# Interleaving the value, gate and branch products with the attention heads in one hand-written order

## The chip, the cores and the metric

The kernel runs on all 8 cores of one Trainium2 chip as one program. Its time is the device time in microseconds of the slowest core, as the median over executions. TensorE does the matrix products, VectorE and ScalarE and GpSimd work on tiles beside it, and SyncE (and to a small part ScalarE) issues the transfers.

## The reference, cut to what matters

One layer of a streaming encoder: a gated feed-forward half step, a mixing step, a second feed-forward half step, final norm. Only the mixing step is touched. On each core there is a context of 1024 prompt rows, of which the last 128 are the core's own, and one running stream of 16 sample rows with a cache of 1024 past rows.

```python
xr, gr, q, k, v, fl, ga, gb = jnp.split(h @ p['w_in'], IN_SPLITS, axis=-1)
...
att = attend(q.reshape(heads), k, v, logf).reshape(bsz, t, ATT_W)
z = jax.nn.sigmoid(ga) * (a_out @ p['w_br_rnn']) + jax.nn.sigmoid(gb) * (att @ p['w_br_att'])
x = x + (1 + mod[:, 5][:, None, :]) * (z @ p['w_out'])
```

`a_out` is the gelu of `gr` times the RG-LRU of the convolved `xr`; `attend` is causal attention with forget decay over 16 heads of 64. `xr`, `k` and `v` are needed for all 1040 rows; `gr`, `q`, `ga`, `gb` and everything from `a_out` on only for the 128 own prompt rows and the 16 sample rows.

## The kernel before, in words

Every fp32 operand of a product is split in two fp32r tiles, `hi` (rounded) and `lo` (the rest), and a product is three matmuls, hi·hi + hi·lo + lo·hi (`mm3`, L395 to L397). Weights come as 1 MB blocks `[128, 2048]`: SyncE loads block b into a slot of `w_raw` (two slots until late, then six; `load_w`), ScalarE writes `w_hi`, and GpSimd or VectorE writes `w_lo` (`split_w_hi`, `split_w_lo`; three slots). A raw slot is free as soon as its `w_lo` is written.

Each engine has its own instruction queue, taken in program order; a wait holds everything behind it. The program is written as stages, one after another on every queue:

- **proj**, first part: for i in 0..3 the blocks `xr`, `gr`, `k`, `q` of 256 columns. Meanwhile VectorE does convolution and recurrence. The last block is `q` 3.
- **proj**, second part: for i in 0..3 the blocks `v` (9 jobs: 8 of 128 rows and one of 16, each 24 matmuls of 256 columns), `ga` and `gb` (`mm_own`: the weights stand in the array and the 144 own columns pass, hi and lo at once, 288 + 144 columns per step of k, 32 matmuls for a block). Values go to DRAM as fp32 from ScalarE's queue, 512 KB at a time.
- **mid**: the four `brr` blocks (`w_br_rnn`), the sample rows' attention over the cache (`kc`, `vc` loaded in two groups of 2 MB each), the preparation of queries and keys, the first head's scores.
- **att**: 16 heads. Step h gives out scores of head h, transposes of the probabilities of h−1, values of h−2. Scores, probabilities and their transposed halves have two buffers each. Values are read back for two heads at a time (`vf`) and split by ScalarE and GpSimd.
- **late**: the blocks `bra` (`w_br_att`) and `out` (`w_out`), again with the weights standing; then the third norm. FFN2 follows.

Of the kernel before, what the change touches and what calls it, by code (L numbers as in the profile page):

```python
# [37 lines left out]
CW = 348  # L38
# [11 lines left out]
PROJ_BLOCKS = ([(kind, i) for i in range(4) for kind in ("xr", "gr", "k", "q")] +  # L50
               [(kind, i) for i in range(4) for kind in ("v", "ga", "gb")])
LATE_BLOCKS = [(kind, j) for kind in ("brr", "bra", "out") for j in range(4)]
# [7 lines left out]
B_LATE = B_PROJ + len(PROJ_BLOCKS)  # L60
# [3 lines left out]

B_DEEP = B_LATE + 8
RAW_RING, HALF_RING = 2, 3
RAW_DEEP, HALF_DEEP = 6, 4


def ring_slots(ring, deep):  # L70

    last, uses, slots = [-1] * deep, [0] * deep, []
    for b in range(N_BLOCKS):
        n = min(range(ring if b < B_DEEP else deep), key=lambda m: last[m])
        slots.append((n, uses[n], last[n]))
        last[n], uses[n] = b, uses[n] + 1
    return slots


RAW_SLOT, HALF_SLOT = ring_slots(RAW_RING, RAW_DEEP), ring_slots(HALF_RING, HALF_DEEP)  # L80

LO_ENGINE = ["vector" if b >= B_FFN2 or b >= B_DEEP and b % 2 == 0 or b in (B_LATE, B_LATE + 1, B_LATE + 4) or
             B_PROJ <= b < B_LATE and PROJ_BLOCKS[b - B_PROJ] in (("v", 1), ("v", 2), ("v", 3)) else "gpsimd"
             for b in range(N_BLOCKS)]
# [4 lines left out]
for _n, (_kind, _i) in enumerate(PROJ_BLOCKS):  # L89
    if _kind == "v":  # L90
        _jobs = [(m, 0) for m in range(9)]
    elif _kind == "xr" and _i == 0:
# [8 lines left out]
OWN_KINDS = ("gr", "q", "ga", "gb")  # L101
N_OWN_GPSIMD, N_OWN_VECTOR = (sum(j[1] in kinds for j in PROJ_JOBS) for kinds in (OWN_KINDS[:2], OWN_KINDS[2:]))
# [21 lines left out]
def program(nc, ctx, a, o):  # L124
# [26 lines left out]
    lam_t = [sb(ctx, f"lam_t{n}", [128, KT]) for n in range(3)]  # L151
    pad_mask = sb(ctx, "pad_mask", [H, KT])
    wfl_raw = sb(ctx, "wfl_raw", [128, KT, H])
    wfl_hi = sb(ctx, "wfl_hi", [128, KT, H], F32R)
    wfl_lo = sb(ctx, "wfl_lo", [128, KT, H], F32R)
    conv_out = sb(ctx, "conv_out", [128, KT, 2 * PAD])
    rg_out = sb(ctx, "rg_out", [128, KT, 2])
    aout = sb(ctx, "aout", [128, 2, KT, NO], F32R)
    aout_hi, aout_lo = aout[:, 0], aout[:, 1]

    ffn_frame = ExitStack()
    ADA_RING = 4
    c_rep = sb(ffn_frame, "c_rep", [128, 2, D])
# [110 lines left out]
    for n in range(RAW_RING, RAW_DEEP - 2):  # L274
        w_raw.append(sb(deep_frame, f"w_raw{n}", [128, 2048]))
# [1870 lines left out]
```

## Time and profile before

| | us |
|---|---|
| median of 3 runs | 1614.91 (1612.53 to 1616.66) |
| the profiled execution, its own time | 1615.64 |
| its span on the slowest core (core 1) | 1613.8 |
| spans of the eight cores | 1593.4 to 1613.8 |
| TensorE busy | 1469.8 (91%) |
| VectorE, ScalarE, GpSimd busy | 938.5, 587.7, 520.8 |

All times below are microseconds from the start of the span of core 1. TensorE's column counts matmul records, whose ends are modelled, so a busy share of 1 says that matmuls follow each other and not that they are dense. PEclk is the granted clock as a share of 2.4 GHz: 1.00 is 2.4 GHz, 0.50 is 1.2 GHz. In this program the stretch from 1137.5 (last matmul of `q` 3) to 1461.5 (root of the third norm) holds all that the change touches.

### The profile page before, as it was taken

To read this page: it belongs to the slowest core of one execution; us is meant where nothing else is said; L and a number is where in the kernel's file an instruction comes from. 1 tells how busy PE (TensorE), PEld (TensorE's weight loads), DVE (VectorE), ACT (ScalarE), POOL (GpSimd) and SP (SyncE) were. 2 spreads that over 40 slices of the span, in tenths; PEclk is the share of its full clock that TensorE was granted. 3 is DMA by queue.
4 is the path that set the end of the run, shared out by engine and by line. 5 is a ranking of instruction groups with operands and counts; after the bars stand their busy time and mean duration, and the time that the engine had idled before them with its cause. 6 is when DMAs were issued, how large, how long until landed. Compare 5 with 4: busy or idle time off the path is not lost. (4 is left out here: it accounts for less than half of the span.)

```text
span 1613.8 us, 23705 instructions; the slowest of 8 cores (1593.4 to 1613.8 us)
## 1 busy us (share of the span) xinstructions
PE 1469.8 (91%) x9953; PEld 1385.7 (86%) x9953; DVE 938.5 (58%) x1401; ACT 587.7 (36%) x834; POOL 520.8 (32%) x228
## 2 busy tenths in 40 slices
PE   1396999999999999999998999999999968878997
PEld 0296999999999999999996989999999847776775
DVE  5976475665746666470427747857510346577674
ACT  2451211111111111111124674574533348545554
POOL 3453233232333233232233334334233227540000
PEclk9698999999999999999998999999999979889999
DMA  8714323241322414211100222223335696633872
GB/s 242 232 47 137 105 79 126 73 168 66 118 105 79 146 63 157 105 53 53 53 27 1 65 89 97 97 89 120 97 130 183 197 249 159 234 131 118 275 269 87
DMA packets 59114, 198.49 MB, mean 123 GB/s; under 512 B 5248, under 2 KB 26512, under 8 KB 45312
## 3 DMA queue, kind: packets, MB, share of 16 engines
q1 hardware_dynamic: 51776, 187.27, 35.5%
q10 hardware_dynamic: 7232, 9.71, 1.7%
q8 instruction: 78, 1.28, 0.3%
q14 instruction: 28, 0.23, 0.0%
HBM read 186.11 MB, written 10.86 MB: 122 GB/s over the span
## 5 line engine op out<-in xcount | busy, mean ns | idle before, releaser
L395 PE MATMUL psum<-acts,w_hi 128*128 128x348 f32 (+1 forms) x1440 | 466.8, 324 | 25.1 <-DVE acts L641 23.5
L362 POOL TENSOR_TENSOR w_lo<-w_raw,w_hi 128x2048 fp32r<-128x2048 f32 x65 | 303.0, 4663 | 513.9 <-ACT w_hi L353 513.9
L396 PE MATMUL psum<-acts,w_hi 128*128 128x348 f32 (+1 forms) x1440 | 466.4, 324 | 0.0
L397 PE MATMUL psum<-acts,w_lo 128*128 128x348 f32 (+1 forms) x1440 | 462.9, 321 | 0.0
L353 ACT ACTIVATE w_hi<-w_raw 128x2048 fp32r<-128x2048 f32 x106 | 202.4, 1911 | 305.0 <-PE psum L397 180.8
L395 PEld LDWEIGHTS psum<-acts,w_hi 128*128 128x128 f32 x1440 | 272.5, 189 | 29.8 <-issue 24.8
L511 DVE CUSTOM_DVE_ANT_0 ada_junk<-ada_w,c_rep 128x1024 f32<-128x1024 f32 x168 | 277.0, 1649 | 27.9 <-DMA b_ada<-in_b_ada 12.0
L396 PEld LDWEIGHTS psum<-acts,w_hi 128*128 128x128 f32 x1440 | 272.1, 189 | 1.3 <-issue 0.5
L397 PEld LDWEIGHTS psum<-acts,w_lo 128*128 128x128 f32 x1440 | 272.5, 189 | 0.0
L755 DVE SCALAR_TENSOR_TENSOR x<-psum,mods,x 128x328 f32<-128x328 f32 (+1 forms) x352 | 160.6, 485 | 76.2 <-PE psum L397 76.2
L395 PE MATMUL psum<-u_hi,w_hi 128*128 128x348 f32 (+1 forms) x528 | 173.1, 328 | 16.6 <-POOL u_lo L751 8.6
L740 DVE TENSOR_TENSOR gu<-psum,gu 128x348 f32<-128x348 f32 (+1 forms) x66 | 34.2, 518 | 246.3 <-PE psum L397 162.6
L751 POOL TENSOR_TENSOR u_lo<-gu,u_hi 128x348 fp32r<-128x348 f32 (+1 forms) x66 | 81.6, 1237 | 276.6 <-ACT u_hi L733 276.6
L396 PE MATMUL psum<-u_lo,w_hi 128*128 128x348 f32 (+1 forms) x528 | 170.4, 323 | 0.0
L397 PE MATMUL psum<-u_hi,w_lo 128*128 128x348 f32 (+1 forms) x528 | 170.2, 322 | 0.0
L362 DVE TENSOR_TENSOR w_lo<-w_raw,w_hi 128x2048 fp32r<-128x2048 f32 x41 | 94.0, 2301 | 74.3 <-ACT w_hi L353 74.1
L733 ACT ACTIVATE u_hi<-gu 128x348 fp32r<-128x348 f32 (+1 forms) x66 | 32.6, 495 | 281.8 <-DVE gu L740 281.8
L395 PEld LDWEIGHTS psum<-u_hi,w_hi 128*128 128x128 f32 x528 | 100.3, 190 | 19.1 <-DVE x L755 10.2
L396 PEld LDWEIGHTS psum<-u_lo,w_hi 128*128 128x128 f32 x528 | 100.8, 191 | 0.1
L397 PEld LDWEIGHTS psum<-u_hi,w_lo 128*128 128x128 f32 x528 | 100.2, 190 | 0.0
L395 PE MATMUL psum<-w_hi,acts 128*128 128x256 f32 (+1 forms) x288 | 81.0, 281 | 2.1 <-DVE w_lo L362 2.1
L396 PE MATMUL psum<-w_lo,acts 128*128 128x256 f32 (+1 forms) x288 | 80.6, 280 | 0.0
(285 smaller groups left out, 2221.8 us busy)
## 6 DMA issues: line engine op xcount, KB each, us to landing
w_raw<-in_w_blocks SPq DMA_DIRECT2D x106, 1024.0 KB, 7.2
ada_w<-in_w_ada SPq DMA_DIRECT2D x88, 512.0 KB, 4.3
kf<-k_ctx SPq DMA_DIRECT2D x32, 256.0 KB, 4.5
k_ctx<-st ACTq DMA_DIRECT2D x8, 512.0 KB, 2.7
v_ctx<-st ACTq DMA_DIRECT2D x8, 512.0 KB, 4.4
kc<-in_cache_k SPq DMA_DIRECT2D x4, 1024.0 KB, 11.4
vc<-in_cache_v SPq DMA_DIRECT2D x4, 1024.0 KB, 9.8
vf<-v_ctx SPq DMA_DIRECT2D x8, 512.0 KB, 5.2
```

Source lines behind the costliest of these rows:

```text
L353: eng.activation(w_hi[m][:], w_raw[n][:], ACT.Copy).then_inc(sem("w_hi_done"), 1)
L362: eng.tensor_tensor(w_lo[m][:], w_raw[n][:], w_hi[m][:].bitcast(F32), ALU.subtract).then_inc(sem(f"w_lo_{name}"), 1)
L395: eng.matmul(out, w[0], act[0], start=first, stop=False)
L396: eng.matmul(out, w[0], act[1], start=False, stop=False)
L397: return eng.matmul(out, w[1], act[0], start=False, stop=last)
L511: eng.tensor_tensor_reduce(ada_junk[:], ada_w[n % ADA_RING][:], c_rep[:, s, :], 1.0, 0.0, ALU.mult, ALU.add, mods[:, n // KT, n % KT, s:s ...
L733: eng.activation(ffn_u(t, c)[0], ffn_gu(n, c), ACT.Copy).then_inc(sem("u_hi0"), 1)
L740: eng.tensor_tensor(ffn_gu(n, c), up_bank(n, 1)[:, 0:ffn_width(c)], ffn_gu(n, c), ALU.mult).then_inc(sem("u_done0"), 1)
L751: eng.tensor_tensor(lo, ffn_gu(n, c), hi.bitcast(F32), ALU.subtract).then_inc(sem("u_lo0"), 1)
L755: last = eng.scalar_tensor_tensor(xt[:, d, at], bank[:, local], mods[:, gate, d, s:s + 1], xt[:, d, at], ALU.mult, ALU.add)
```

## The change

The order of work in that stretch is now one list, `MIX`, which every engine walks. The heads' steps stand between value jobs; the gate and `brr` products too; the sample rows' attention comes after the heads, between the `bra` products.

```diff
+MIX = (
+    [("ga", 0), ("ga", 1)] + v_jobs(0, 0, 3) + [("ga", 2)] + v_jobs(0, 3, 6) + [("ga", 3)] + v_jobs(0, 6, 9) +
+    [("prep", 0)] + v_jobs(1, 0, 2) + [("prep", 1)] + v_jobs(1, 2, 3) + [("brr", 0)] + v_jobs(1, 3, 5) + [("prep", 2), ("brr", 1)] +
+    v_jobs(1, 5, 6) + [("prep", 3)] + v_jobs(1, 6, 7) +
+    [("step", 0)] + v_jobs(1, 7, 8) + [("brr", 2), ("step", 1)] + v_jobs(1, 8, 9) +
+    v_jobs(2, 0, 1) + [("step", 2), ("brr", 3)] + v_jobs(2, 1, 3) + [("step", 3)] + v_jobs(2, 3, 5) + [("step", 4)] +
+    v_jobs(2, 5, 7) + [("step", 5)] + v_jobs(2, 7, 9) + [("step", 6)] +
+    v_jobs(3, 0, 2) + [("step", 7)] + v_jobs(3, 2, 4) + [("step", 8)] + v_jobs(3, 4, 6) + [("step", 9)] +
+    v_jobs(3, 6, 8) + [("step", 10)] + v_jobs(3, 8, 9) +
+    [("gb", 0), ("step", 11), ("gb", 1), ("gb", 2), ("step", 12), ("gb", 3)] + [("step", h) for h in range(13, 17)] +
+    [("step", 17), ("scores", 0), ("step", 18), ("bra", 0), ("turn", 0), ("bra", 1), ("scores", 1), ("values", 0), ("bra", 2),
+     ("out_s", 0), ("turn", 1), ("bra", 3), ("values", 1), ("zturn", 0), ("out_s", 1)])
```

Gate, branch and output products are turned round: the 128 own rows stand in the array and 512 weight columns pass (12 matmuls of 512 columns for a block). The 16 sample rows are done in plain fp32 from the raw block, so a raw slot is held until they are through:

```diff
+    def rows_tensor(eng, kind, n):
...
+            last = mm3(eng, rows_bank(kind, n), (hi[:, k, at:at + OWN], lo[:, k, at:at + OWN]), w_cols(b, kk, 0, 512, 512),
+                       k == 0, k == KT - 1)
...
+    def rows_samples(eng, kind, n, values_before):
...
+            for g in range(4):
+                last = eng.matmul(psum[32 * g:32 * g + 32, at:at + 128], act[:, k, :], raw[:, 512 * kk + 128 * g:512 * kk + 128 * g + 128],
...
     def raw_free(eng, b):
 
         wait_w(eng, b)
+        if b in ROW_BLOCKS:
+            eng.wait_ge(sem("rows_sampled"), ROW_BLOCKS.index(b) + 1)
```

There are two raw slots for all blocks up to `bra` 1. The blocks' loads and splits stand at places worked out from the list. Evaluated, for block: load ahead of item, split behind item: `v` 0: `ga` 0, `ga` 0; `ga` 2: `ga` 1, second `v` 0 job; `gb` 2: `gb` 0, step 11; `bra` 1 and `bra` 2: `gb` 3, step 14; `bra` 3, `out` 0, `out` 1: step 16. From `ga` 2 on VectorE writes every `w_lo`; `v` 0's is GpSimd's.

SyncE's queue at the beginning, and around `gb` 3:

```diff
+    def mix_sync(eng):
+        eng.wait_ge(sem("own_summed"), N_OWN)
+        eng.dma_start(q_dram.rearrange("t p q -> p t q"), q_own[:, :, 0:OWN]).then_inc(sem("q_stored"), 16)
+        for at, item in enumerate(MIX):
+            kind = item[0]
+            for b in LOAD_AT:
+                if LOAD_AT[b] == at:
+                    load_w(eng, b)
...
+            elif item == ("gb", 3):
+                acts_free(eng)
+                eng.dma_start(fs_f, fs_dram).then_inc(sem("fs_loaded"), 16)
+                load_cache_k(eng, 0)
+                load_cache_v(eng, 0)
+            elif item == ("scores", 1):
+                load_cache_k(eng, 1)
+            elif item == ("values", 0):
+                load_cache_v(eng, 1)
```

Values are split once, at the value job (ScalarE hi, VectorE lo, from PSUM), and stored hi beside lo by SyncE, 256 KB a job through two buffers; each head reads 512 KB of them ready for use, in step h for use in step h + 2:

```diff
-                    eng.dma_start(v_dram[:, 4 * half:4 * half + 4, 256 * i:256 * i + 256], rows).then_inc(sem(f"st_stored{half}"), 16)
...
+        eng.dma_start(v_dram[m][:, 4 * i:4 * i + 4, :], v_st[n][:].bitcast(F32).rearrange("p h l d -> p h (l d)")
+                      ).then_inc(sem(f"v_stored{n}"), 16)
...
+    def load_values(eng, h):
+        if h >= 2:
+            eng.wait_ge(sem("pa_pv"), h - 1)
```

Scores, probabilities and transposed halves have one buffer each now; `head_scores` waits for the exponential of the head before:

```diff
+    def step_tensor(eng, h, pairs_before):
+        if 2 <= h < H + 2:
+            head_values(eng, h - 2, pairs_before)
+        if 1 <= h < H + 1:
+            head_turn(eng, h - 1)
+        if h < H:
+            head_scores(eng, h)
+        if h >= 4 and h % 2 == 0:
+            pair_turn(eng, (h - 4) // 2)
```

`ga` 0 starts when all projection banks are free (`rows_moved_wait` waits for `proj_free` of all jobs). `bra` 0 waits until `att_lo` of all heads is written (`ring_free` of all). The sums of the own jobs for `ga` and `gb`, `add_addends`, GpSimd's `w_lo` work in the late stage and the splitting of read-back values are gone. The second norm writes the sample rows once more in fp32 (8 small ScalarE instructions). SBUF is laid out by hand in one arena.

## Rows read from the trace of the kernel before

**Rows 1.** Busy time by stage: stretch, its length, busy (x instructions) per engine, PEclk, DMA, GB/s.
```profile
1137.50:1275.40 137.90, 133.94 (x1123) 131.07 (x1121) 31.48 (x31) 54.38 (x86) 43.04 (x19) 1.00 0.44 146
1275.40:1335.20 59.80, 43.50 (x372) 32.04 (x372) 27.17 (x37) 27.09 (x30) 21.90 (x7) 0.80 0.89 232
1335.20:1412.90 77.70, 66.77 (x454) 60.64 (x455) 47.50 (x86) 52.59 (x74) 49.94 (x21) 0.90 0.69 203
1412.90:1461.50 48.60, 40.95 (x272) 40.15 (x272) 38.29 (x59) 22.07 (x27) 18.66 (x7) 0.85 0.37 131
```
**Rows 2.** The same of short stretches: v 0, ga 0 and gb 0, FFN2 512 columns, FFN2 samples.
```profile
1137.53:1162.90 25.37, 25.37 (x217) 24.86 (x217) 15.79 (x10) 11.54 (x15) 11.19 (x4) 1.00 0.41 121
1162.90:1171.00 8.10, 8.01 (x66) 7.80 (x64) 2.35 (x3) 3.30 (x5) 0.00 (x0) 1.00 0.09 28
1558.04:1562.94 4.90, 4.90 (x23) 3.89 (x21) 3.47 (x4) 1.02 (x2) 0.00 (x0) 1.00 0.81 288
1554.49:1556.26 1.77, 1.77 (x66) 1.77 (x68) 1.09 (x2) 1.77 (x2) 0.00 (x0) 1.00 0.79 329
```
**Rows 3.** The same: one head's scores, transposes, values; the sample rows' scores.
```profile
1371.95:1373.00 1.05, 1.05 (x7) 0.87 (x7) 0.91 (x4) 1.05 (x3) 1.05 (x1) 1.00 0.67 211
1373.00:1373.80 0.80, 0.80 (x11) 0.80 (x9) 0.64 (x2) 0.32 (x1) 0.72 (x2) 1.00 0.44 128
1373.80:1375.62 1.82, 1.82 (x20) 1.82 (x17) 1.11 (x2) 1.54 (x2) 1.82 (x1) 1.00 0.36 110
1283.35:1287.25 3.90, 3.90 (x32) 1.46 (x31) 1.11 (x4) 0.79 (x1) 3.65 (x2) 1.00 0.99 378
```
**Rows 4.** Timelines of ScalarE, GpSimd and VectorE behind the last q job: start, duration.
```profile
1142.37 0.39 ACT L1021 ACTIVATE own_tmp<-psum 128x288 f32<-128x288 f32 x1
1142.66 1.91 ACT L353 ACTIVATE w_hi<-w_raw 128x2048 fp32r<-128x2048 f32 x1
1144.65 4.72 POOL L362 TENSOR_TENSOR w_lo<-w_raw,w_hi 128x2048 fp32r<-128x2048 f32 x1 [27.06 <-ACT w_hi L353]
1149.32 1.97 POOL L1148 TENSOR_TENSOR q_own<-own_tmp 128x144 f32<-128x144 f32 x2
1169.27 2.29 DVE L362 TENSOR_TENSOR w_lo<-w_raw,w_hi 128x2048 fp32r<-128x2048 f32 x1 [1.50 <-ACT w_hi L353]
```
**Rows 5.** Issue to landing of line 339 (w_raw) between 1130 and 1290.
```profile
DMA to landing us min/median/max: 5.2/6.6/12.5
```
**Rows 6.** DMA issues of the whole execution: size, median to landing.
```profile
v_ctx<-st ACTq DMA_DIRECT2D x8, 512.0 KB, 4.4
...
vc<-in_cache_v SPq DMA_DIRECT2D x4, 1024.0 KB, 9.8
vf<-v_ctx SPq DMA_DIRECT2D x8, 512.0 KB, 5.2
```
**Rows 7.** Stretches: behind a TensorE gap; the samples' second scores; DMA saturated.
```profile
936.00:942.00 6.00, 4.96 (x13) 4.02 (x14) 0.00 (x0) 5.34 (x10) 0.66 (x1) 0.50 0.18 58
1302.32:1309.17 6.85, 6.85 (x31) 2.20 (x35) 5.19 (x7) 3.84 (x4) 0.00 (x0) 0.50 1.03 271
1316.00:1324.00 8.00, 5.51 (x75) 4.27 (x73) 2.83 (x2) 3.92 (x4) 2.36 (x1) 0.71 1.02 366
```
**Rows 8.** One head off TensorE: minimum, rounding, exponential, rest (timelines of VectorE, ScalarE).
```profile
1345.86 1.22 DVE L1694 TENSOR_REDUCE stat<-psum 128x1 f32<-128x1024 f32 x1
1346.73 1.02 ACT L1658 ACTIVATE pT_hi<-psum 128x1024 fp32r<-128x1024 f32 x1 [0.27 <-PE psum L1605]
1347.65 1.11 ACT L1663 ACTIVATE pr<-psum,stat 128x1024 f32<-128x1024 f32 x1
1347.78 1.22 DVE L1697 TENSOR_TENSOR pT_lo<-psum,pT_hi 128x1024 fp32r<-128x1024 f32 x1 [0.71 <-ACT pT_hi L1658]
```
**Rows 9.** Waits between 1137.5 and 1461.5 (in total, times, longest); the third norm's root.
```profile
PE psum L1319 <- DMA kc<-in_cache_k: 5.9, 1, 5.9
...
1461.53 0.35 ACT L586 ACTIVATE psum<-psum,cols 128x144 f32<-128x144 f32 x1 [0.60 <-PE psum L573]
```

## What the change does to the time: the prediction

> **What bounds the kernel now.** I read the profile in this order: the spans and clocks of the cores (no die stands out), the busy shares, the busy time by stage, the chain of work that ended last, TensorE's timeline in the touched stretch, then the waits and transfers there. TensorE is busy 91% of the span, and the chain runs mostly over its matmuls, so a change pays only by taking matmul time or TensorE's idle and slow time away. The stages show where that is [rows 1]. In the values' stage TensorE is busy 133.9 of 137.9 us at full clock: nothing to gain. In the three stages behind it, 1275.4 to 1461.5, it is busy 43.5, 66.8 and 41.0 us at clocks of 0.80, 0.90 and 0.85. At full clock that busy time is 0.80 × 43.5 + 0.90 × 66.8 + 0.85 × 41.0 = 129.8 us out of 186.1: 56 us are idle or slow. That is the most that interleaving can win. The reader should see there idle time that is latency (minimum, exponential, rounding, [rows 8]) or a transfer (5.9 us for the cache keys, [rows 9]), and that a gap costs twice: behind a gap of 4 us the clock was 0.50 for 6 us, and the sample rows' second scores, behind the 5.9 us, took 6.85 us at 0.50 where the first took 3.90 [rows 3, 7].
>
> **The products turned round.** A gate block before is 32 matmuls, 4.0 us (two blocks in 8.0, [rows 2]). After, it is 12 matmuls of 512 columns; FFN2 has 21 such in 4.90 us, 0.233 each, so 2.8 us. Its sample part is half of FFN2's 1.77 us, 0.9 [rows 2]. 3.7 instead of 4.0 us, over 20 blocks −6 us; bounds 0 and −10.
>
> The Trainium skill (TensorE: Matmul & The Clock Gate, on matmul pacing) gives start to start as N/2.4 GHz plus 2.5 ns when warm, so 185 ns for a 288 + 144 pair and 216 ns for 512. By that the old block would cost 3.0 and the new one 3.5 us, +10 us over 20 blocks. The trace has 250 ns for the pair and 233 ns for 512 [rows 2]; it decides.
>
> **The beginning, 1137.5.** `ga` 0 needs all banks free. The last q job's copy ends at 1142.8 because ScalarE has the decay of tile 7 ahead of it [rows 4]; before, the value job took a bank that was free. Idle 5.3 us. `ga` 1's `w_lo` is done at 1149.4 [rows 4], when `ga` 0 (partly at half clock) is through; `ga` 1 ends at about 1153. `v` 0 is loaded only when `ga` 0's sample part has freed its raw slot, and SyncE waits ahead of that for the last own sums, 1151.3 [rows 4], and stores q first. With 6.6 us of landing [rows 5], 1.4 for the q store's 512 KB ahead of it at 366 GB/s [rows 7], ScalarE's 1.9 and GpSimd's 4.7 [rows 4], `v` 0 is ready at 1166.5. So 29.0 us pass for 7.4 of work: **21.6 us lost**, and 3 more for 6 us at half clock behind it. Before, this seam cost nothing. Bounds: 18 (landing 5.2, no load behind the q store) and 31 (landing 12.5).
>
> **The interleaved part, to the end of `gb` 3.** Values 4 × 25.4 = 101.5 [rows 2]. Twelve row blocks × 3.7 = 44.4. Steps 0 to 12 at 1.05 + 0.80 + 1.82 [rows 3]: 13 scores, 12 transposes, 11 values, five pair transposes of 0.35: 45.0. Between two steps stand two value jobs, 5.6 us; minimum and exponential need 2.7 with their hops and the rest's 1.2 follows [rows 8], so the heads' latency is hidden and the clock holds at 1.0. Added work lies beside that: VectorE's 32 rests of values (about 0.4 each, between 0.3 and 1.2), SyncE's 32 stores of 256 KB and 16 loads of 512 KB. The store's buffer comes back within 4.4 us or less [rows 6] plus 1 us of splitting, against 5.6 between uses: covered, with under a microsecond to spare where no step stands between; without the cover up to 0.5 us a job.
>
> Row blocks that follow each other closely expose the chain load 6.6, hi 1.9, lo 2.3 = 10.8 us, since the slot is held for the samples. `gb` 2 is loaded behind `gb` 0; step 11 and `gb` 1 cover 7.4: 3.4 lost. `ga` 2: its hi stands behind the second value job, 1.6 lost. `brr` 1, loaded behind the queries, keys and decays, and with ScalarE held by it: 1, between 0 and 4. Sum: 21.6 + 3 + 101.5 + 44.4 + 45.0 + 6.0 = 221.5; **`gb` 3 ends at 1359**.
>
> **The end, from 1359.** No value jobs are left, and one buffer for scores and probabilities makes a step a chain: minimum 1.2, rest of the head before 1.2, its values 1.8, transposes 0.8, scores 1.05, hops: 6.2 us for 3.7 of work. Step 13: 3.7. Step 14: 6.2 + 1.8 for the clock, ends at +11.7. Step 15 needs the values of head 13. SyncE issues them behind `bra` 1 and `bra` 2, the decays, the cache keys and the cache values: 2.1 + 4.2 MB plus their own 0.5, 6.9 MB through one queue. At 366 GB/s that is 19 us, at 271 it is 25.5 [rows 7]; I take the middle, 22, plus 2.5 to start and land: +24.4. **12.7 us idle.** Then: step 15 at half clock 6.7, step 16 5.4 + 2, step 17 4.3 + 1, sample scores 3.9 + 2: +49.7. `bra` 0 waits for the last pair's rest, queued on ScalarE behind the samples' exponential: 3.5. `bra` 0, transposes, `bra` 1: 7.6. Scores 3.9, values 2.4, `bra` 2, transposes, `bra` 3: 7.3. The second 2 MB of cache values, issued behind the first values: 9.8 [rows 6] against 7.3, 2.5 lost. Rest of the values and turning 3.7, `bra`'s samples 3.5, z 0.5, four `out` blocks with samples and transposes 16.2, the tail through the gated sums and eight squares 8.3 (two `w_hi` stand ahead of the squares). Sum +109: **root of the norm at 1468** against 1461.5 [rows 9].
>
> So +6 us on a span of 1613.8: 1620. The execution's own time lay 1.8 above its span, and 0.7 above the median: **1621**. FFN2 and everything ahead of 1137.5 are as before; the 8 extra ScalarE writes of the second norm lie in about 5 us of slack ahead of the last chunk.
>
> **The rivals.**
>
> *Faster, 1601.* One mechanism: the values of head 13 do not wait, because the loads ahead of them drain at the rate of the best microseconds or do not hold up later ones. That removes 12.7 us, and with the gap gone the clock stays up through the last heads (3 + 2 + 2 of surcharges): −20. For it: the 366 GB/s was measured with mixed traffic. Against: small loads behind the caches landed late before. It decides as soon as the wait is under 6 us.
>
> *No change, 1611 to 1619.* The loss at the beginning and the gain of the middle hold, and the last heads' wait is 7 to 10 us: 366 GB/s and 5.2 us landings throughout.
>
> *Much slower, 1638.* The two raw slots bind more often: landings go up to 12.5 in this stage [rows 5], and now the queue carries twice the value traffic. At four places (`v` 0, `brr` 1, `gb` 2, `out` 2) 4 us more each, +16, with the clock falling behind each.
>
> *The Trainium skill's pacing* would give the turned products +16 against my −6. In rows: 20 blocks at 0.8 us more than I take, 1637. The rows of FFN2 leave that little room.
>
> That the change doesn't do what it says has no room: products and order are explicit.
>
> **How the numbers follow.** Slower near my forecast 0.33, much slower 0.12, pacing 0.02; no change 0.22; faster 0.31. Within 0.3%, 4.8 us, is what a measurement of this kernel can't tell from no change. My sum lies little above that bound, so of the first case some belongs to no change and is counted there already. The range reaches from the faster case to beyond the much slower one: 1599 to 1641. The likeliest case alone: 1616 to 1630.
>
> **What would show it.** Right: TensorE idle about 21 us between 1137 and 1167, waiting for GpSimd's `w_lo`; then a clock of 1.0 and hardly a gap until about 1359; a gap of about 13 us ended by the transfer of a head's values; half clock around the sample rows. 20 row blocks at 2.8 us. Wrong: value jobs further apart than 2.82 us without a step between (the stores bind); steps 14 to 17 nearer 4 than 6 us; the first gap under 15 us; gaps before many row blocks.

## The result, and the profile after

Before 1613.72 us (median of 4), after 1644.66 us: a ratio of **1.0184** (95% interval 1.0158 to 1.0210), 30 us slower. The profiled execution took 1645.82 us, its span on core 5 is 1643.9. One of the four executions of after, at 1777.87 us, showed a lower clock on all its cores (0.80 to 0.82) and is left out of the ratio. The direction was forecast; the size (1621) was too small, and the time lies outside the range (1599 to 1641).

The touched stretch runs on core 5 from 1134.9 (last product of `q` 3) to 1492.0 (root of the third norm): 357.1 us, where it was 324.0 [rows 1]. FFN2 behind it takes 151.9 us, before 152.3. Busy time by stage of the kernel after, columns as in [rows 1] (length, TensorE, weight loads, VectorE, ScalarE, GpSimd, clock, DMA, GB/s); the stages are the beginning, the interleaved part to the end of `gb` 3, the last steps, the sample rows with `bra` and `out`, and last a part of the second:

```profile
1134.90:1161.90 27.00, 10.31 (x89) 7.60 (x88) 11.82 (x11) 10.83 (x10) 11.07 (x4) 0.75 0.28 98
1161.90:1370.10 208.20, 195.25 (x1646) 178.05 (x1646) 96.39 (x142) 94.69 (x143) 40.14 (x25) 0.95 0.68 186
1370.10:1417.40 47.30, 26.89 (x133) 24.66 (x129) 20.23 (x27) 18.99 (x22) 4.72 (x2) 0.65 0.80 247
1417.40:1492.00 74.60, 59.60 (x616) 42.71 (x615) 27.22 (x42) 26.36 (x37) 0.49 (x3) 0.82 0.50 170
1262.04:1341.06 79.02, 78.79 (x648) 75.64 (x645) 42.63 (x73) 36.84 (x63) 17.65 (x8) 1.00 0.74 191
```

Busy time times clock is the work at full clock: 7.7 + 185.5 + 17.5 + 48.9 = 259.6 us. Before it was 133.9 + 129.8 = 263.7 [rows 1]. So the work shrank by 4 us, and what is idle or slow grew from 60 to 97.5: 19.3 at the beginning, 22.7 in the middle, 29.8 in the last steps, 25.7 behind them. The middle is what the change is built for, and there the heads cost no idle time of their own: in the fence's last line, from step 3 to step 10, TensorE is busy 78.8 of 79.0 us at clock 1.00. What was won there was paid for at its edges and at three row blocks (`brr` 1, `brr` 3, `gb` 2). TensorE's waits from 1130 to 1450 (in total, times, longest) name the bills:

```profile
PE psum L456 <- POOL w_lo L431: 11.5, 2, 11.3
PE psum L1635 <- issue: 10.0, 1, 10.0
PE psum L456 <- DVE w_lo L431: 9.6, 3, 4.2
PE psum L1635 <- DVE pT_lo L1708: 9.5, 3, 4.9
PE psum L456 <- DVE att L1713: 6.6, 1, 6.6
PE psum L456 <- ACT own_tmp L1071: 5.2, 1, 5.2
PE psum L456 <- DVE v_st L1314: 3.1, 1, 3.1
```

L456 is a product's first matmul, L1635 a head's values. Before, the longest waits were 5.9 us (cache keys, [rows 9]) and 4.3 us. Five of these seven lines end with a part of a weight block (`w_lo`) or with something that stood behind one; the `issue` line is head 13's values, as below.

The turned row block, `gb` 0 and its samples, and the transfers of the stretch:

```profile
1341.06:1343.95 2.89, 2.89 (x15) 2.07 (x13) 1.27 (x4) 1.75 (x4) 1.31 (x1) 1.00 0.61 140
1343.95:1344.96 1.01, 1.01 (x34) 0.81 (x33) 0.00 (x0) 0.00 (x0) 1.01 (x1) 1.00 0.09 16
```
```profile
w_raw<-in_w_blocks SPq DMA_DIRECT2D x28, 1024.0 KB, 7.2
v_ctx<-v_st SPq DMA_DIRECT2D x32, 256.0 KB, 3.4
kf<-k_ctx SPq DMA_DIRECT2D x32, 256.0 KB, 4.8
vs<-v_ctx SPq DMA_DIRECT2D x16, 512.0 KB, 6.0
kc<-in_cache_k SPq DMA_DIRECT2D x4, 1024.0 KB, 11.8
vc<-in_cache_v SPq DMA_DIRECT2D x4, 1024.0 KB, 15.4
```

A block is 3.9 us against 4.0 [rows 2], so turning is worth 0.1 and not 0.3 a block. The transfers of values were 16 of 512 KB before [rows 6]; now 32 stores and 16 loads share SyncE's queue with weights, keys and caches, and a cache value block lands after 15.4 us in the median instead of 9.8 (the first two, at the end of the heads, after 20).

**How a wait arises: a split in its place.** ScalarE at brr 1:

```profile
1206.78 2.01 ACT L1504 ACTIVATE k_rest<-fp_f 64x1024 fp32r<-64x1024 f32 x2
1213.09 1.91 ACT L422 ACTIVATE w_hi<-w_raw 128x2048 fp32r<-128x2048 f32 x1 [4.31 <-DMA w_raw<-in_w_blocks]
1214.91 0.36 ACT L1303 ACTIVATE v_st<-psum 128x256 fp32r<-128x256 f32 x1
```

The value job behind `w_hi` had been in its bank since about 1207.6. It is rounded at 1214.9, because ScalarE stands at a block that has not landed; TensorE, two banks on, waits 3.1 us, and its next value job takes 5.3 us instead of 2.9 at half clock. The block was issued at 1205.6, behind the queries, decays and keys. At `brr` 3 ScalarE stood 4.85 us in the same way, `w_lo` ended at 1255.6, and TensorE lost 3.6 us and 2.5 more by the clock. From `v` 0 to the end of `gb` 3 (1161.9 to 1370) ScalarE's waits for a block are:

```profile
ACT w_hi L422 <- DMA w_raw<-in_w_blocks: 13.7, 5, 4.9
```

**The last steps.** ScalarE, VectorE and SyncE's queue behind `gb` 3:

```profile
1370.52 1.28 ACT L1439 ACT_TABLE_LOAD   x1
1371.81 0.60 ACT L1439 ACTIVATE gb_rows<-psum 128x512 f32<-128x512 f32 x1
...
1372.51 1.91 ACT L422 ACTIVATE w_hi<-w_raw 128x2048 fp32r<-128x2048 f32 x1
1374.31 1.01 ACT L1668 ACTIVATE pT_hi<-psum 128x1024 fp32r<-128x1024 f32 x1
```
```profile
1374.44 2.29 DVE L431 TENSOR_TENSOR w_lo<-w_raw,w_hi 128x2048 fp32r<-128x2048 f32 x1 [3.62 <-ACT w_hi L422]
...
1377.37 1.21 DVE L1705 TENSOR_REDUCE stat<-psum 128x1 f32<-128x1024 f32 x1
```
```profile
1380.10 9.40 SPq L1584 DMA_DIRECT2D vs<-v_ctx  x2
```

Scores of head 13 are there at 1374.8, their minimum starts at 1377.4: `bra` 0's split stands ahead of it. Then SyncE itself is stuck. Two loads of cache values took it 3.1 and 4.3 us to issue, and the loads of values for heads 13 and 14 behind them 4.0 and 5.3 (one row of 9.40 us), where an issue elsewhere takes about 0.4. `bra` 1, `bra` 2 and the caches, 6.3 MB, had been issued since 1370.2; the first of them, `bra` 1, landed at 1377.0. Head 13's values land at 1397.1, 17.0 us after their issue, and step 15 starts at 1397.2.

### The profile page after: what moved, and what is told of

Same layout as the page of the kernel before. It is cut to its first block and busy times, and to the rows that moved or that the text cites. A ratio compares the mean times of both kernels' runs of the same rounds, so it can differ in the third digit from the quotient of the medians.

```text
span 1643.9 us, 24296 instructions; the slowest of 8 cores (1631.4 to 1643.9 us)
## 1 busy us (share of the span) xinstructions
PE 1480.6 (90%) x10213; PEld 1378.5 (84%) x10213; DVE 948.0 (58%) x1411; ACT 584.0 (36%) x838; POOL 442.6 (27%) x209
## 5 line engine op out<-in xcount | busy, mean ns | idle before, releaser
L456 PE MATMUL psum<-acts,w_hi 128*128 128x348 f32 (+1 forms) x1440 | 467.9, 325 | 23.7 <-DVE acts L705 21.6
L431 POOL TENSOR_TENSOR w_lo<-w_raw,w_hi 128x2048 fp32r<-128x2048 f32 x52 | 243.1, 4676 | 400.2 <-ACT w_hi L422 400.2
L456 PEld LDWEIGHTS psum<-acts,w_hi 128*128 128x128 f32 x1440 | 272.4, 189 | 28.5 <-issue 22.9
L456 PE MATMUL psum<-u_hi,w_hi 128*128 128x348 f32 (+1 forms) x528 | 173.2, 328 | 14.6 <-POOL u_lo L815 7.7
L431 DVE TENSOR_TENSOR w_lo<-w_raw,w_hi 128x2048 fp32r<-128x2048 f32 x54 | 124.0, 2303 | 89.4 <-ACT w_hi L422 89.4
L456 PE MATMUL psum<-w_hi,acts 128*128 128x256 f32 (+2 forms) x320 | 99.2, 310 | 26.1 <-POOL w_lo L431 11.5
L456 PEld LDWEIGHTS psum<-u_hi,w_hi 128*128 128x128 f32 x528 | 100.5, 190 | 16.7 <-DVE x L819 8.5
L457 PE MATMUL psum<-w_lo,acts 128*128 128x256 f32 (+2 forms) x320 | 96.5, 302 | 0.0
## 6 DMA issues: line engine op xcount, KB each, us to landing
vc<-in_cache_v SPq DMA_DIRECT2D x4, 1024.0 KB, 15.4
```

What stands on the lines that cost most here:

```text
L431: eng.tensor_tensor(w_lo[m][:], w_raw[n][:], w_hi[m][:].bitcast(F32), ALU.subtract).then_inc(sem(f"w_lo_{name}"), 1)
L456: eng.matmul(out, w[0], act[0], start=first, stop=False)
L457: eng.matmul(out, w[0], act[1], start=False, stop=False)
```

## The experiments

Times are given against the kernel before, which ran beside each; 0.001 of ratio is 1.6 us, and the intervals are about ±0.0025, so a single edit of a few microseconds is read in its waits. The difference between two such ratios is uncertain by 0.0035 to 0.004, some 6 us: by their totals alone e1, e2, e4, e5, e7 and e9 can't be told from after, e3 stands at the edge, and e6, e8 and e15 against e13 are clear. Waits vary too where nothing was changed: over after, e1, e3, e4, e5 and e7, none of which touches those blocks, the one at `brr` 1 went from 3.1 to 4.7 us and the one ahead of `brr` 3 from 2.6 to 5.7.

**e1: the beginning.** `v` 0 loaded ahead of the wait for the own sums and of the q store; its `w_lo` on VectorE.

```diff
     def mix_sync(eng):
+        load_w(eng, B_P2 + 2)
         eng.wait_ge(sem("own_summed"), N_OWN)
...
-                if LOAD_AT[b] == at:
+                if LOAD_AT[b] == at and b > B_P2 + 2:
...
-LO_ENGINE = ["vector" if b >= B_P2 + 3 else ...
+LO_ENGINE = ["vector" if b >= B_P2 + 2 else ...
```

> The changed kernel with two edits at its beginning: v 0's weights are loaded as soon as ga 0's sample products free the slot, ahead of the wait for the own sums and of the q store; and v 0's w_lo is written by VectorE instead of GpSimd. Theory (each loss is a latency chain of its own, queues and slots, and losses add up): in the changed kernel the load was issued at 1148.96 and could have been at 1146.6, and w_lo took GpSimd 4.5 us against VectorE's 2.3; so TensorE's wait of 11.3 us ahead of v 0 falls to 6.5 to 7, and the total by 4 to 5 us. Rival (the transfers' volume bounds the interleaved part, so that what is won early is waited for later): the wait falls as much, and the total by less than 1.5 us.

Ratio 1.0158 (1.0135 to 1.0181), 4.2 us less than after. The wait ahead of `v` 0 went from 11.3 to 6.1 us. As expected: the start is one serial chain, and its links can be shortened one by one.

**e2: brr 1 and brr 3.**

```diff
-... [("step", 2), ("brr", 3)] + v_jobs(2, 1, 3) + [("step", 3)]
+... [("step", 2)] + v_jobs(2, 1, 3) + [("brr", 3), ("step", 3)]
+SPLIT_AT[block_of("brr", 1)] = MIX_AT["v", 1, 2]
```

> The changed kernel with brr 3 placed two value jobs later (behind v 2's jobs 1 and 2 instead of ahead of them), and the split of brr 1 placed one value job later in ScalarE's and VectorE's queues. Theory: TensorE lost 3.1 us at the second half of v 1 because ScalarE waited for brr 1's transfer with a value job's rounding queued behind it, and 3.6 us ahead of brr 3, whose chain of load, hi and lo took 13 us against 11 of cover; about 2.5 us of half clock stood behind each. All of that goes: 9 to 12 us less in total. Rival (transfers' volume, with values stored split and read back): the waits move to the next blocks, v 2, v 3 or gb 0; under 4 us are won.

Ratio 1.0188 (1.0152 to 1.0225): nothing won where I had expected 9 to 12 us, so my theory was incomplete. The wait at `brr` 1 fell only to 2.2 us. From 1255 to 1270:

```profile
PE psum L1636 <- DVE s_sum L1433: 3.7, 1, 3.7
PE psum L457 <- DVE v_st L1315: 3.0, 1, 3.0
```

The wait ahead of `brr` 3 is gone, but its split kept its place in ScalarE's queue and the value jobs behind it wait instead (3.0). And a step's values may not start until VectorE has summed the sample part of the row block ahead of them (they share a bank); with `brr` 3 straight ahead of step 3 that is 3.7 us. The total is what the rival had forecast. Of the two waits one, the 3.7, has no transfer in it, and the other is again a split that stood ahead of its landing, for 6.8 us on ScalarE. How much volume adds to that landing e2 can't say; e6 bears on it.

**e3: the first cache values behind step 15.**

```diff
             elif item == ("gb", 3):
                 load_cache_k(eng, 0)
-                load_cache_v(eng, 0)
...
                 step_sync(eng, item[1])
+                if item[1] == 15:
+                    load_cache_v(eng, 0)
```

> The changed kernel with the first 2 MB of cache values (vc, group 0) issued behind step 15's loads instead of at gb 3. Theory: the 10.0 us ahead of step 15 are the values of head 13 behind 6.9 MB in one queue; with 2.1 MB less ahead of them they land about 7 us earlier and are issued without waiting for room in the queue; the gap falls to 1 to 4 us, the clock comes back sooner, the total falls by 7 to 11 us. Rival (a step's own chain and the late cache transfers bound the end): the gap falls, but the sample rows' scores or values wait for kc or vc instead, and under 3 us are won.

Ratio 1.0145 (1.0117 to 1.0174), 6.3 us less. The gap ahead of step 15 fell from 10.0 to 2.3 us, `pT_lo`'s own. This shows the queue as its cause. The total is just short of the 7 to 11 us that I expected: the clock did not come back sooner (0.50 in the sample scores, as before the edit), and the untouched waits at `brr` 1 and `brr` 3 were 1.5 and 1.4 us longer than in after.

**e4: splits of bra 0 and bra 3 later.**

```diff
+SPLIT_AT[B_LATE] = MIX_AT["step", 14]
+for _b in (B_LATE + 3, B_LATE + 4):
+    SPLIT_AT[_b] = max(SPLIT_AT[_b], MIX_AT["step", 18])
```

> The changed kernel with the splits of bra 0 moved from gb 3 to behind step 14, and those of bra 3 from behind the first sample scores to behind step 18, in the queues of ScalarE and VectorE. Theory: step 14 starts 3 to 4 us earlier, but step 15 waits for the transfer of head 13's values as before, so that is swallowed; bra 0, which waited 6.6 us for the last pair's rest behind bra 3's split (1.9 on ScalarE, 2.3 on VectorE), starts 3 to 4 us earlier, and that alone stays: total 3 to 4.5 us less. Rival (all losses simply add): 7 us less. Other rival (the clock gate makes the end of a wait worth nothing): under 1.5 us.

Ratio 1.0170 (1.0143 to 1.0198), 2.3 us less, a little under the 3 to 4.5 expected and within the uncertainty of none. Step 14's wait fell from 4.9 to 2.45 us and the one ahead of step 15 grew from 10.0 to 11.5: swallowed. `bra` 0's wait fell from 6.6 to 2.8.

**e5: gb 1 to gb 3 between the steps.**

```diff
-    [("gb", 0), ("step", 11), ("gb", 1), ("gb", 2), ("step", 12), ("gb", 3)] + [("step", h) for h in range(13, 17)] +
+    [("gb", 0), ("step", 11), ("gb", 1), ("step", 12), ("gb", 2), ("step", 13), ("gb", 3)] + [("step", h) for h in range(14, 17)] +
```

> The changed kernel with the last gate blocks spread between the heads' steps: gb 0, step 11, gb 1, step 12, gb 2, step 13, gb 3, step 14, instead of gb 0, step 11, gb 1, gb 2, step 12, gb 3, step 13, step 14. Theory (the end of the heads is set by the transfer of head 13's values, 27 us behind the end of gb 3): gb 2's wait of 4.2 us and step 14's of 4.9 us go, but gb 3 ends only about 2 us earlier, since step 13 now stands ahead of it, and step 15 still starts 27 us behind it, so the idle time ahead of step 15 grows from 10 to over 17 us and the total falls by 1 to 3 us. Rival (each step's own latency is what is lost): 8 to 10 us less.

Ratio 1.0157 (1.0129 to 1.0185), 4.4 us less: more than 3, far from 8. `gb` 2's wait fell from 4.2 to 1.3 us, with a new one of 1.5 ahead of `gb` 3; step 14's went from 4.9 to 0.6, and step 15 has one of 4.6 for its `pT_lo`. The long idle time did not grow to the 17 us ahead of step 15 that I expected: it moved to step 16 and is 11.4 us. Now head 14's values stand behind the caches, since 13's were issued ahead of them. Spreading the blocks doesn't help while the queue decides.

**e6: every value store twice.**

```diff
-            eng.wait_ge(sem(f"v_stored{n}"), 16 * use)
+            eng.wait_ge(sem(f"v_stored{n}"), 32 * use)
...
+        for dram in (v_dram, v_again):
+            eng.dma_start(dram[m][:, 4 * i:4 * i + 4, :], ...).then_inc(sem(f"v_stored{n}"), 16)
```

> The changed kernel with every value store issued twice, the second time to a second array that nobody reads: 8.4 MB more in the interleaved part, twice the storing. The buffers come back only when both have landed. Rival (volume of transfers bounds the interleaved part): each wait for weights grows with it, 10 us or more in total. Theory (chains of single transfers and their place in the queues, not volume): the waits at brr 1, brr 3 and gb 2 grow by about a microsecond each, and the value jobs' buffers start to bind where two jobs stand together: 1 to 5 us in total.

Ratio 1.0260 (1.0227 to 1.0294), 12 us more: my number was too low, the volume does count. It comes in at one place above all. Waits of `w_lo` and ScalarE at `brr` 3:

```profile
PE psum L457 <- DVE w_lo L432: 17.9, 3, 10.5
```
```profile
1260.67 1.91 ACT L423 ACTIVATE w_hi<-w_raw 128x2048 fp32r<-128x2048 f32 x1 [11.94 <-DMA w_raw<-in_w_blocks]
```

10.5 us there, where the runs with single stores had 2.6 to 5.7, and 5.7 instead of 4.2 at `gb` 2. `brr` 3's load took 14.2 us from issue to landing instead of 8.8. Weights landed in 8.3 instead of 6.5 us in the median (1130 to 1350), and ScalarE's waits for blocks in the interleaved part add up to 30.5 us instead of 13.7. Where a chain has slack the same traffic costs nothing; the waits at the beginning and in the last steps didn't move by more than 0.2 us.

**e7: dummy matmuls in two gaps.**

```diff
+                if item == ("ga", 1):
+                    for _ in range(42):
+                        eng.matmul(ps[6], acts_hi[:, 0, 0:128], acts_hi[:, 0, 0:512], start=True, stop=True)
...
+                if item[1] == 14:
+                    wait_gates(eng, "gb", 1)
+                    for _ in range(45):
+                        eng.transpose(ps[ROWS_BANK][:, 0:128], ident[:], ident[:])
```

> The changed kernel with dummy matmuls in two of its gaps, into a free bank: 42 of 512 columns behind ga 1's samples (about 10 of the 11.3 idle us), 45 fp32 transposes behind the products of step 14 (5 to 9 of the 10 idle us ahead of step 15). Theory (a gap costs twice, its length and the half clock behind it): v 0's first three jobs take 8.6 us instead of 12.1, steps 15 to 17 run at full clock for the most part, and the total falls by 5 to 8 us though nothing real was done earlier. Rival (the half clock lies beside waits that end at a set time): the matmuls get faster and the waits longer, under 2 us.

Ratio 1.0165 (1.0140 to 1.0189), 3.1 us less: half a hit, and by the total alone not clear of none. First three jobs of `v` 0, step 14, the second filler, and step 15 behind it:

```profile
1165.92:1176.47 10.55, 8.77 (x72) 8.56 (x72) 3.20 (x4) 4.31 (x5) 1.15 (x2) 1.00 0.49 151
1383.50:1390.70 7.20, 7.13 (x30) 6.75 (x31) 0.75 (x4) 2.09 (x4) 2.35 (x1) 0.50 0.97 282
1390.70:1396.00 5.30, 5.28 (x47) 5.04 (x46) 3.36 (x4) 3.92 (x5) 0.00 (x0) 0.97 0.99 315
1400.40:1406.80 6.40, 6.38 (x29) 5.68 (x29) 0.73 (x3) 1.02 (x1) 0.00 (x0) 0.57 0.18 48
```

The three value jobs run dense at 1.00 (the 10.55 hold a wait of 1.8 for `ga` 2): 8.8 us instead of the 10.3 they took behind the idle gap. The 45 transposes ran in 5.2 us with 0.97 of the clock granted, behind a step 14 at 0.50; in after, where TensorE stood idle at that place, it was 0.50 from 1390.7 on. But they filled half of the gap only: 4.4 us of idle time were left, the clock fell again 0.9 us into step 15, and the step ran at 0.57. So a gap does cost twice, and a filler that ends 4.4 us ahead of the work does not save its clock, while the one at the beginning, which left 1.7 us, did.

**e8: a new order.** Four value jobs ahead of `ga` 0, 12 us of work between blocks of one slot, splits 8.3 us of work behind their loads, `gb` between the last steps, and e1's early load, e3's and e4's moves. Three waits and places beside the list change with it: the first value jobs wait only for their own bank, `bra` 0 stands ahead of step 17 and waits only for the first eight heads, and the third norm's squares stand ahead of the next two `w_hi`. The core of it:

```diff
+    v_jobs(0, 0, 4) + [("ga", 0)] + v_jobs(0, 4, 6) + [("ga", 1), ("prep", 0)] + v_jobs(0, 6, 9) + v_jobs(1, 0, 4) +
...
+    [("step", 12), ("gb", 2), ("step", 13), ("gb", 3), ("step", 14), ("step", 15), ("step", 16), ("bra", 0), ("step", 17), ...
+    while _at < first_at(_b) - 2 and _us < LAND_US:
...
+        _at += 1
...
```

> The changed kernel with a new order and places: four value jobs ahead of ga 0 (the value jobs wait only for their own bank), at least 12 us of work between the end of a row block and the next one in its slot, splits placed 8.3 us of work behind their load, gb blocks between the last steps, the first cache values behind step 15, bra 0 between steps 16 and 17 (it needs the first eight heads only), bra 3's and out 0's splits behind step 18, the third norm's squares ahead of the next two w_hi. All products and transfers are as before. Theory (chains and places, not volume and not the turned products): the 20 us of the beginning, 11 us at brr 1, brr 3 and gb 2 with their half clock, 10 us of head 13 and 8 us of splits go for the most part: 35 to 50 us less than the changed kernel, at or below the kernel before. Rival (the interleaved order as such costs, through the queues and the single buffers): waits come back elsewhere, less than 20 us won.

Ratio **0.9980** (0.9960 to 1.0000), 33 us less than after. The same products and transfers in another order take back all that the change had lost, so neither the turned products nor the volume as such can be its cause. Nor did the transfers get faster: blocks issued between 1130 and 1350 landed in 7.9 us in the median, later than after's 6.5. Where it was won, by stage (the beginning to the third value job, from there to the end of `gb` 3, the end; step 13 now stands ahead of `gb` 3):

```profile
1134.20:1151.06 16.86, 5.71 (x50) 5.50 (x48) 11.79 (x12) 7.43 (x8) 6.50 (x3) 0.79 0.11 32
1151.06:1369.90 218.84, 203.23 (x1715) 183.53 (x1715) 100.08 (x148) 101.77 (x150) 48.73 (x28) 0.95 0.69 186
1369.90:1457.30 87.40, 68.41 (x715) 53.23 (x715) 44.24 (x63) 39.63 (x52) 2.38 (x4) 0.90 0.78 259
```

Idle or slow are 11 us at the beginning (in the 5.7 us of work there the clock was still up), 26 in the middle and 26 at the end; in after it was 19, 23 and 55.5. So the 33 us come from the end and, in a smaller part, from the beginning. The middle won nothing. ScalarE, which in after waited there 13.7 us for blocks, waits for none, since the splits stand behind their landings; but TensorE is idle for 15 us all the same, in small waits for VectorE (rests of values, `w_lo`, the gated products). Two gaps were left: 11.2 us ahead of the third value job (VectorE still had a decay tile to do) and 8.8 us ahead of step 16 for head 14's values.

**e10 to e14: the last gap, moved about.** e10 loads the first keys, `bra` 1 and `bra` 2 behind step 15; e11 has a second order in addition; e12 is e11 with the first cache values loaded last, `bra` 1 split behind step 17, `bra` 2 behind the samples' turn and `bra` 3 and `out` 0 behind `bra` 1; e13 is e12 with two value jobs between steps 0 and 1 and `ga` 3 one job later; e14 is e8 with `bra` 1 and `bra` 2 behind head 14's values and nothing else.

```diff
                 if item[1] == 15:
+                    load_cache_k(eng, 0)
+                    load_w(eng, B_LATE + 1)
                     load_cache_v(eng, 0)
+                    load_w(eng, B_LATE + 2)
```

> The reordered kernel (e8) with the first cache keys and the blocks bra 1 and bra 2 also loaded behind step 15's values instead of at gb 3. In e8 TensorE was idle 8.8 us ahead of step 16, waiting for the values of head 14, which stood behind the keys and the two blocks, and 3 us more were lost by half clock behind it. Theory (one queue, small transfers behind large ones): that gap goes, 8 to 12 us less than e8, ratio to the kernel before 0.991 to 0.993. Rival (the keys are then late for the sample rows' scores, which stand 20 us behind step 15): a gap moves there, under 3 us won.

> The same as e10 with another order of the list: ga 0 and ga 1 inside the first three value jobs (in e8 the third value job waited 11.2 us, to 1151.1, for VectorE, which still had the last decay's recurrence ahead of the first job's rest), two value jobs around most even steps, row blocks of one kind further apart. Theory: ga 0 and ga 1 take 4 to 8 of the 11 idle us at the beginning, the small waits for VectorE (1.5 to 2.5 us each at seven places in e8) become fewer: 5 to 12 us less than e10, ratio to the kernel before 0.984 to 0.989. Rival (the start is bound by ga 0's own weights, ready 12 us behind the last q job, and the value jobs cannot catch up): within 3 us of e10.

> The second order (e11) with the splits moved behind what their late loads had stopped: in e10 and e11 the gap ahead of step 16 had gone (8.8 to 2.5 us), but bra 2's w_hi and w_lo stood behind step 17 on ScalarE and VectorE, waited there for the transfer that I had moved back, and the last head's scaling and the samples' minimum stood behind them: TensorE idle 12.5 us (e10) and 14.1 us (e11). Now bra 2 is loaded ahead of the cache values and split behind the first turn of the samples, bra 3 and out 0 behind bra 1. Theory (a split placed ahead of its transfer's landing stops its engines, whatever stands behind): that gap falls to 3 us, the clock stays up through the sample rows, 10 to 14 us less than e11: ratio to the kernel before 0.992 to 0.995. Rival (the transfers of the end, 8 MB in 60 us, bound it): the gap moves to bra 2, bra 3 or the cache values, under 5 us won.

> As e12, with two value jobs instead of one between steps 0 and 1 (where e11 waited 3.3 us for the exponential) and ga 3 one value job later (where e11 waited 2.9 us for its w_lo). Theory: both waits go and little comes back, 3 to 6 us less than e12, ratio 0.989 to 0.992. Rival (they move to brr 0 and brr 1, which now stand one job later behind closer loads): within 1.5 us of e12.

> The reordered kernel e8 with one change: bra 1 and bra 2 are loaded behind the values of head 14 (ahead of step 15's) instead of at gb 3; the cache keys stay at gb 3, all splits stay. In e8 head 14's values stood behind the keys and both blocks, 4.2 MB, and TensorE was idle 8.8 us. Theory: with 2.1 MB ahead of them they land about 6 us earlier, that gap falls to 2.5 us (the step's own chain), and unlike in e10 to e12 nothing large is moved past the point where it is needed: 6 to 10 us less than e8, ratio to the kernel before 0.992 to 0.994. Rival (the end moves 13.6 MB in 60 us, and whatever is moved back there is waited for): a new gap at bra 1, the keys' second half or the cache values, less than 2 us won.

Ratios: e10 1.0049 (1.0026 to 1.0071), e11 1.0011 (0.9986 to 1.0036), e12 1.0041 (1.0019 to 1.0062), e13 1.0042 (1.0014 to 1.0070), e14 0.9992 (0.9979 to 1.0005). One wait of each, of e10, e12 and e14:

```profile
PE psum L1653 <- DVE o_rows L1711: 12.5, 1, 12.5
```
```profile
PE psum L1759 <- DMA kc<-in_cache_k: 9.8, 1, 9.8
```
```profile
PE psum L1756 <- DMA kc<-in_cache_k: 4.0, 1, 4.0
```

In e10 to e13 the 8.8 us ahead of step 16 fell to 2.5, in e14 to 3.7, and in none is the total below e8's. In e10 and e11 `bra` 2's split met its late load and stood ahead of the last head. In e12 and e13 the second half of the keys stood behind three weight blocks. e14 came closest to a clean trade, 8.8 us against 3.7 and 4.0 for the keys, and e8 and e14 can't be told apart; e14's trace also has waits of 2.6 and 3.0 us for the values of two earlier heads, which its edit doesn't touch. My expectations were wrong in the total for e10, e12, e13 and e14, and the rival (what is moved back is waited for) was right. e11 came out 6 us below e10, within the 5 to 12 that I expected (uncertain by 5), but its ratio is not the 0.984 to 0.989 that I had forecast, since e10 itself had missed. e13's two small waits of 3 us came back ahead of a `brr` block (1.8) and in the value jobs (2.2 and 3.3).

**e15: each load by its need.** e13 with the keys at `gb` 3, `bra` 1, `bra` 2 and the cache values behind step 15, `bra` 3 at step 16, `out` 0 and `out` 1 behind the keys' second half, the last two split behind `bra` 2.

> The order of e13 with the loads of the end spread by when they are needed: keys at gb 3, bra 1, bra 2 and the first cache values behind step 15's values, bra 3 at step 16, out 0 and out 1 only behind the keys' second half. In e13 the keys' second half was waited for 7.9 us behind the three blocks, and bra 1's transfer 2 us. Theory: both go, the rest stays: 8 to 12 us less than e13, ratio 0.992 to 0.996. Rival (as above): waits move to out 0 or the last cache values, under 3 us won.

Ratio **0.9977** (0.9966 to 0.9989), 10 us less than e13, as expected, though e13's miss stays in the ratio (forecast 0.992 to 0.996). It is faster than both kernels, than the one before by 3.7 us (1.8 to 5.5). The stretch, from the last product of `q` 3 to the root of the norm, takes 320.5 us on core 5, where before it was 324.0:

```profile
1135.10:1373.50 238.40, 211.95 (x1793) 191.39 (x1792) 121.48 (x164) 112.08 (x163) 55.98 (x31) 0.96 0.64 176
1373.50:1455.60 82.10, 66.57 (x687) 49.95 (x685) 40.90 (x57) 36.60 (x47) 0.48 (x3) 0.90 0.82 273
```

The keys' waits are 3.6 us together where e13 had 7.9, the samples' turn ahead of `bra` 1 waits 2.9 instead of 4.5, and the 2.1 for the cache values are gone. So the end is a matter of order, not of volume alone: the same megabytes, 8 us of waits fewer.

**e9: half of the values' reading.** From head 2 on four of the eight row tiles of the values are loaded, so the kernel leaves part of the attention out: it uses an earlier head's values in the other four.

```diff
+        m = KT if h < 2 else KT // 2
+        eng.dma_start(vs[h % 2][:, 0:m].bitcast(F32), v_dram[0:m, :, h, :]...
```

> The changed kernel with only four of the eight row tiles of the values read back for each head from head 2 on, 256 KB instead of 512 KB a head (the other tiles keep an earlier head's values, so this leaves part of the attention out); 3.7 MB less in the interleaved part, as many transfers. Doubling the stores (4.2 MB more, 32 more transfers) had cost 12 us, 7 of them in the wait ahead of brr 3, so the place in the queue is not the whole cause, as I had thought. Theory now (volume counts where a transfer on the path shares the queue with others): the waits at brr 1 and brr 3 shrink by 1 to 2 us together and the wait ahead of step 15 by less than a microsecond: 1 to 4 us less in total. Rival (bandwidth bounds the interleaved part): 8 us or more less. Other rival (only the number of transfers counts): no change.

Ratio 1.0166 (1.0142 to 1.0190), 2.9 us less and not clear of none, with 9.0 instead of 10.0 us ahead of step 15. The waits at `brr` 1 and `brr` 3, which I expected to shrink by 1 to 2 us, are 0.4 and 0.7 longer, no more than they vary anyway. Beside e6 the two edits are not of one size: e6 adds 8.4 MB (32 stores of 256 KB; the 4.2 in my expectation was a slip), e9 takes away 3.7. What both fit is that a landing time shows only where a chain has no slack; that less traffic wins nothing at all isn't shown.

## Why the prediction was wrong, step by step

- **The beginning: right.** 27.0 us from the last q product to `v` 0, forecast 29.0, with the two waits named (5.2 for ScalarE's copy, 11.3 for GpSimd's `w_lo`). The forecast's own terms add up to 28.4, and its upper bound of 31 is 27.5 by its landing of 12.5 us alone. The half clock behind it cost 1.8, forecast 3 (three jobs in 10.3 us busy where 8.5 are due).
- **The turned products: too small a cost.** 3.9 us a block, forecast 3.7, inside the bounds but 2.6 us on the ten blocks behind `v` 0. The sample part is 1.0 instead of 0.9, the rest of TensorE's time for the 12 matmuls 2.9 instead of 2.8.
- **The interleaved part: failed at the row blocks that follow each other closely.** From `v` 0 to the end of `gb` 3 it took 208.2 us, forecast 192.5. I had put 1 us for `brr` 1 and nothing for `brr` 3; they cost 11.6 (3.1 and 3.6 idle, 4.9 by half clock). The chain of 10.8 us stood in my working, but with the median landing of 6.6 us in a queue that I had myself said would carry more; at `brr` 3 the landing was 8.8. And I had let a late block hold up only its own product. It holds up ScalarE, and with it the value jobs and heads behind it. The waits at these blocks are seen in the trace; a cure of them was not. e2 and e8 took ScalarE's or TensorE's wait away there, and as much idle time came back in the same stage, for VectorE. `gb` 2 cost 5.7, forecast 3.4, the difference being half clock. With 2.6 for the row blocks and 1.4 for the value jobs, less 1.2 at `v` 0's clock, these are the 15.7 us. Value jobs and heads were as forecast: 102.9 and 44.8 us, forecast 101.5 and 45.0.
- **Steps 13 to 17: right in kind, short in size.** The wait for head 13's values was there, 10.0 us (forecast 12.7), and e3 shows that its cause was the queue. The values came 27.1 us behind `gb` 3 instead of 24.4. Step 14 ended 5.4 us later than forecast, because `bra` 0's split and the sigmoid's table stood ahead of its minimum and exponential. `bra` 0's place behind `gb` 3 was in the list of splits, and I did not price it. The Trainium skill (DMA: Bandwidth & Descriptors, on queues, rings and completion order) says that on each transfer engine the descriptors of one issuing queue are taken in ring order. By that a small load issued behind the caches is begun behind them, and the traces agree: in after the cache values land at 1392.8 and 1395.5 and head 13's values at 1397.1, in e5 the cache values at 1399.0 and 1401.7 and head 14's at 1404.3.
- **Behind the steps: failed at one term.** `bra` 0 waited 6.6 us, forecast 3.5, since `bra` 3's `w_hi` (1.9) and `w_lo` (2.3) stand ahead of the last pair's rest; e4 shows it. Of the other 4.7 us half is here: `bra`'s samples took 5.9 us, at 0.60 of the clock, where I had taken 3.5. The whole end took 121.9 us, forecast 109.
- **The rivals.** The one that came nearest is "much slower": slots and landings bind, with the clock falling behind each. I gave it 0.12, put it at four places of which two came (`brr` 1, `gb` 2), and gave it no share of what it does to the queues of other engines. With it the range should have reached over 1650. "Faster" is out: it wanted the wait for head 13's values under 6 us, and it was 10.0. "No change" had its wait of 7 to 10 us come true, but neither the middle nor the rest of the end. "Pacing" is out: a turned block cost 3.9 us and not 4.5 (its +16 is the distance from +10 to my −6).

The failing was one of kind: I walked TensorE's order in detail and the orders of ScalarE and VectorE only where I expected TensorE to wait. Every weight block has a place in four queues, and the waits stand where one of them comes early in one queue and late in another.

What stays open: why no order tried made the middle shorter (e8 loses 26 us there, after 23), and how the 33 us of e8, won at the end and the beginning, divide among its moves, the narrower waits of `bra` 0 and of the first value jobs included. e1, e3 and e4 gave 4, 6 and 2 us each on their own, each uncertain by about 6; the rest was changed together. How much of the waits at `brr` 1 and `brr` 3 is traffic is open as well: e6 says that more of it lengthens them, and no run with less shows them shorter.

## What to carry to other kernels

In a program with in-order queues a weight block's split is a barrier on its engine: place it by when its transfer lands, and count what stands behind it. Walk every engine's queue at the places where a new order puts blocks close together, with a landing time of the busy queue and not of the quiet one, and put the loads of a crowded stretch in the order in which they are needed. Here the heads cost TensorE no idle time in the middle of the interleaving, but most of what could be lost or won lay at its end and its beginning: fill them too, or part of what they leave idle is paid again at half clock.

## What the runs showed of the hardware

- A VectorE operation on two SBUF tensors stood still while GpSimd wrote a `w_lo`. After, behind the last q job:

```profile
1140.88 1.23 DVE L1232 SCALAR_TENSOR_TENSOR xpad<-rt,xpad 128x1040 f32<-128x1040 f32 x1
1142.15 5.48 DVE L1234 TENSOR_TENSOR it<-it,xpad 128x1040 f32<-128x1040 f32 x1
```
```profile
1141.86 4.67 POOL L431 TENSOR_TENSOR w_lo<-w_raw,w_hi 128x2048 fp32r<-128x2048 f32 x1 [27.07 <-ACT w_hi L422]
```

  5.48 us for an operation that takes 1.24 elsewhere, and it ends 1.1 us behind GpSimd's. The Trainium skill (SBUF — State Buffer, on the two separate sides) says that the pair of ports is locked for the whole instruction of whichever starts first; the trace agrees. The same operation took 5.42 us in e8, ahead of the third value job's rest; it is part of why that job waited until 1151.

- Issuing is not always short: behind 6.3 MB issued since 1370.2 SyncE stood 9.3 us in two loads of values in after (4.0 and 5.3), and behind 4.2 MB 6.6 us in e8 (2.2 and 4.4), where an issue elsewhere takes about 0.4.
- Small fp32 transposes can keep the granted clock up: 45 of 128 columns ran 5.2 us at 0.97 in e7 (behind a stretch at 0.50), and 42 fp32r matmuls of 512 columns 9.8 us at 1.00. What stood behind them differed: after 4.4 us of idle time the next step ran at 0.57, after 1.7 us the value jobs at 1.00.
